# Zero-padded queries for the absorbed keys, class products moved between other scores, one P.V product for three groups, and class-order sums on GpSimd

**Trace summary.** How to read it: one execution, slowest core, us unless ns; L and a number is a source line. 1 busy time by engine, 2 the same in 40 slices (tenths; PEclk the granted TensorE clock), 3 DMA queues, 4 the chain that set the end, 5 groups by cost and what they waited for, 6 DMA issues and landing times.

```text
span 221.2 us, 3989 instructions; the slowest of 8 cores (219.4 to 221.2 us)
## 1 busy us (share of the span) xinstructions
PE 216.2 (98%) x1715; PEld 143.1 (65%) x1715; DVE 94.4 (43%) x193; ACT 80.1 (36%) x135; POOL 2.9 (1%) x15
## 2 busy tenths in 40 slices
PE   8999999999999999999999999999999999999994
PEld 8888777996987768976686867353333333333594
DVE  1699248999499955674754030040010010000233
ACT  4589098966150374531234242310011011000142
POOL 2000000000020000000000000000000000000000
PEclk9988898999899999999999999999889889999999
DMA  6999999999997099999999999999999999998001
GB/s 131 308 330 313 335 341 342 338 334 354 327 347 231 30 280 287 345 335 345 373 338 311 326 347 339 345 342 356 348 345 338 338 344 341 356 326 311 9 3 47
DMA packets 11393, 65.45 MB, mean 296 GB/s; under 512 B 1648, under 2 KB 2800, under 8 KB 3952
## 3 DMA queue, kind: packets, MB, share of 16 engines
q1 hardware_dynamic: 11232, 65.20, 87.7%
q10 hardware_dynamic: 144, 0.00, 0.0%
HBM read 64.94 MB, written 0.26 MB: 295 GB/s over the span
## 4 chain that ended last, share of the span: by engine, by line
PE 96%; DVE 2%; issue 0%; ACT 0%; POOL 0%; POOLq 0%
PE bank L1340 17%; PE bank L1444 14%; PE bank L973 10%; PE bank L975 9%; PE bank L974 9%; PE bank L1041 5%; PE bank L1005 5%; PE bank L1493 3%; PE bank L1130 3%; PE bank L1024 3%; PE bank L1390 2%; PE bank L1214 2%; PE bank L1178 1%; PE bank L1204 1%; PE bank L1194 1%; PE bank L1224 1%
## 5 line engine op out<-in xcount | busy, mean ns | idle before, releaser
L973 PE MATMUL bank<-WX 128*128 128x512 f32 (+2 forms) x112 | 41.4, 370 | 0.0
L975 PE MATMUL bank<-WX 128*128 128x512 f32 (+2 forms) x112 | 39.0, 348 | 0.0
L974 PE MATMUL bank<-WX 128*128 128x512 f32 (+2 forms) x112 | 39.0, 348 | 0.0
L1340 PE MATMUL bank<-arena 128*64 128x512 f32 x136 | 31.1, 606 | 0.0
L973 PEld LDWEIGHTS bank<-WX 128*128 128x128 f32 x112 | 21.7, 193 | 4.1 <-issue 1.9
L975 PEld LDWEIGHTS bank<-WX 128*128 128x128 f32 x112 | 21.6, 193 | 2.7
L974 PEld LDWEIGHTS bank<-WX 128*128 128x128 f32 x112 | 21.7, 194 | 2.3 <-issue 0.3
L1340 PEld LDWEIGHTS bank<-arena 128*64 128x64 f32 x136 | 9.5, 139 | 17.5 <-issue 17.3
L929 DVE TENSOR_TENSOR arena<-bank,arena 128x256 f32<-128x256 f32 x2 | 0.8, 424 | 40.9 <-ACT arena L611 40.9
L1444 PE MATMUL bank<-late,arena 128*64 128x512 f32 x64 | 16.6, 666 | 0.0
L1444 PE MATMUL bank<-arena 128*64 128x512 f32 x64 | 15.4, 629 | 0.0
(11 more groups left out here) (232 smaller groups left out, 290.8 us busy)
## 6 DMA issues: line engine op xcount, KB each, us to landing
arena<-wst SPq DMA_DIRECT2D x42, 1024.0 KB, 16.9
late<-wst SPq DMA_DIRECT2D x14, 1024.0 KB, 12.7
arena<-twos_in SPq DMA_DIRECT2D x2, 1024.0 KB, 12.4
arena<-ones_in SPq DMA_DIRECT2D x3, 512.0 KB, 7.1
arena<-ctab SPq DMA_DIRECT2D x1, 528.0 KB, 16.1
arena<-first SPq DMA_DIRECT2D x2, 256.0 KB, 3.2
arena<-gpost SPq DMA_DIRECT2D x2, 256.0 KB, 8.0
arena<-xo SPq DMA_DIRECT2D x1, 256.0 KB, 11.0
```

The source lines that it names most:

```text
L973: mm(dst, a[0], b[0], start=start, stop=False)
L974: mm(dst, a[0], b[1], start=False, stop=False)
L975: return mm(dst, a[1], b[0], start=False, stop=stop)
L1340: ins = mm(dst[half * OWN:(half + 1) * OWN, :], x, cols_of(n, o, o + 512), start=start, stop=stop)
```

**Starting point.**

| what | value |
|---|---|
| time, median of 3 runs | 225.16 us (225.13 to 225.58) |
| profiled execution: its own time, span of its slowest core | 222.94 us, 221.2 us |
| TensorE busy | 216.2 us (98% of the span) |
| VectorE, ScalarE, GpSimd busy | 94.4, 80.1, 2.9 us |
| DMA | 65.45 MB, mean 296 GB/s |
| 60 to 82 us: TensorE, VectorE, GpSimd busy | 22.00, 19.76, 1.61 us |
| 82 to 101 us: TensorE busy, VectorE busy | 18.14, 11.72 us |
| 101 to 137 us: TensorE busy | 36.00 us |
| 137 to 190 us: TensorE busy, granted clock | 53.00 us, 0.92 and 0.91 |

**Computes.**

```python
# sparse attention: 6 query heads on 2 key heads, 3 groups
o = gi[..., 0:1] * o_c + gi[..., 1:2] * o_s + gi[..., 2:3] * o_w
# dilated attention: three pairs of heads
DIL_PAIRS = ((128, 1), (512, 4), (2048, 16))   # window, step
s = jnp.einsum('bhqd,bhqjd->bhqj', qi, ki) - slope * dist
p, lse = _softmax_masked(s, pos >= 0)
outs.append(jnp.einsum('bhqj,bhqjd->bhqd', p, vi))
```

**Change tried.** The queries of the two far dilated pairs are written by ScalarE into a zeroed buffer `QD`, one block of 128 columns for each pair, with each head's half of the rows and zeros in the other half. `absorb` then needs one matmul of 128 rows by 128 columns where it had two of 64 rows by 64 columns, and the evictions to `AQ` become plain copies. Both groups are absorbed one after the other, and class products 0 and 1 follow the first sparse scores; 2 and 3 follow the second layer of the compression. P.V runs over the three groups in one matmul of 192 columns. GpSimd adds x tiles 0 to 3; VectorE adds tiles 4 to 7, at other places of its program.

```diff
         aQT = take(11 * OWN) -> take(7 * OWN)
...
+            # gpsimd
+            def whole_x(n):
+                if n >= XBUF:
+                    pool.wait_ge(S["class_mm"], n - XBUF + 1)
+                nc.gpsimd.tensor_tensor(XS[n % XBUF].rearrange("p (r j) -> p r j", r=4),
+                                        Xhi[:, n, :].bitcast(fp32).rearrange("p (j r) -> p r j", r=4),
+                                        Xlo[:, n, :].bitcast(fp32).rearrange("p (j r) -> p r j", r=4),
+                                        ALU.add).then_inc(S["whole_set"], 1)
             pool.wait_ge(S["x_lo"], KT)
             pool.wait_ge(S["lev_mm"], 1)
             pool.wait_ge(S["kt_mm"], 2)
+            for n in range(XBUF):
+                whole_x(n)
+            pool.wait_ge(S["whole_set"], XBUF)
             pool.wait_ge(S["r_done"], 1)
...
             # scalar
-            nc.scalar.activation(QT[:, 3:5, :].rearrange("p n (r i) -> p n r i", r=4),
-                                 bank[2][:, 256:384].rearrange("p (n i r) -> p n r i", n=2, r=4), ACT.Copy)
-            for hh in range(2):
-                r = slice(hh * HD, (hh + 1) * HD)
-                ins = nc.scalar.activation(QD[r, :].rearrange("p (r h i) -> p h r i", r=4, h=2)[:, hh],
-                                           bank[2][r, 192:256].rearrange("p (i r) -> p r i", r=4), ACT.Copy)
+            for n in range(NG):
+                for hh in range(2):
+                    r = slice(hh * HD, (hh + 1) * HD)
+                    ins = nc.scalar.activation(QD[r, n, :].rearrange("p (r h i) -> p h r i", r=4, h=2)[:, hh],
+                                               bank[2][r, 192 + n * OWN:192 + (n + 1) * OWN].rearrange("p (i r) -> p r i", r=4), ACT.Copy)
...
+                nc.scalar.activation(AQ[:, g, 0:4, :].rearrange("p k c -> p (k c)"), bank[2 * g][:, :], ACT.Copy).then_inc(S["a_act"], 1)
             absorbed(0)
+            absorbed(1)
             act.wait_ge(S["ch_mm"], 1)
...
-            absorbed(1)
...
             # vector
             lo(P_D0)
-            dve.wait_ge(S["x_lo"], KT)
-            dve.wait_ge(S["kt_mm"], 2)
-            for n in range(XBUF):
-                whole_x(n)
...
             absorbed(0)
+            absorbed(1)
             dve.wait_ge(S["ch_sig"], 1)
...
             score(0)
             score(1)
-            absorbed(1)
+            dve.wait_ge(S["whole_set"], XBUF)
+            whole_x(4)
+            whole_x(5)
             weigh(0)
             weigh(1)
...                                       # c2_ev: copies of the compressed keys and values
-            whole_x(4)
-            whole_x(5)
+            whole_x(6)
+            whole_x(7)
             dve.wait_ge(S["cs_mm"], 1)
...                                       # five operations on the compressed scores
-            whole_x(6)
-            whole_x(7)
             scaled((S["half_done"], 4), DK0, bank[0][:, 0:NEAR], R[:, NEAR0:SEQ])
...
             # tensor, absorb(g)
                 for n in range(KT):
-                    for hh in range(2):
-                        r = slice(hh * HD, (hh + 1) * HD)
-                        ins = mm(bank[2 * g + hh][:, n * OWN:(n + 1) * OWN], cols_of(P_DK, g * DM + n * P, g * DM + (n + 1) * P)[r, :],
-                                 QT[r, 3 + g, :], start=(n == 0), stop=(n == KT - 1), skip_group_check=True)
+                    ins = mm(bank[2 * g + n // 4][:, n % 4 * P:(n % 4 + 1) * P], cols_of(P_DK, g * DM + n * P, g * DM + (n + 1) * P),
+                             QD[:, 1 + g, :], start=True, stop=True)
...
             absorb(0).then_inc(S["a_mm"], 1)
+            pe.wait_ge(S["cmp_ev"], 2)
+            absorb(1).then_inc(S["w_used"], 1)
...
             scores(0)
-            absorb(1).then_inc(S["w_used"], 1)
+            pe.wait_ge(S["a_act"], 2)
+            pe.wait_ge(S["a_dve"], 2)
+            class_scores(0)
+            class_scores(1)
             ready(P_D0)
-            pe.wait_ge(S["a_act"], 1)
...                                       # first rows of P_D0, second layer of the compression
-            pe.wait_ge(S["a_act"], 2)
-            pe.wait_ge(S["a_dve"], 2)
-            class_scores(0)
-            class_scores(1)
+            class_scores(2)
+            class_scores(3)
             rows_job(P_D0, P, bank[1][:, 0:NEAR], NEAR0).then_inc(S["w_used"], 1)
             pe.wait_ge(S["c2_ev"], 1)
...                                       # compressed scores
-            class_scores(2)
-            class_scores(3)
...
-            for u in range(5):
-                add_values(u)
+            pe.wait_ge(S["t_ev"], 6)
+            for b in range(2):
+                for j in range(TT):
+                    for k in range(NKV):
+                        r, c = slice(k * HD, (k + 1) * HD), slice(b * P + k * HD, b * P + (k + 1) * HD)
+                        mm(bank[7][r, 0:NG * OWN].rearrange("p (g t) -> p g t", g=NG), V[:, j, c],
+                           PT[:, b:b + 5:2, j, k * OWN:(k + 1) * OWN], start=(b == 0 and j == 0), stop=False, skip_group_check=True)
...                                       # compressed part of P.V, 12 records
-            add_values(5)
```

More of the change, by code:

```diff
@@ L71 @@
 FREED = (("ad_done", 1), ("hgo_mm", 1), ("vk_mm", 1), ("vk_mm", 1), ("w_used", P_VA + 1), ("w_used", P_VA + 1), ("s_mm", 7),
-         ("vk_mm", 2), ("vk_mm", 2), ("t_mm", 6), ("w_used", P_VB + 1), ("w_used", P_VB + 1), ("pv_done", 6))
+         ("vk_mm", 2), ("vk_mm", 2), ("t_mm", 6), ("w_used", P_VB + 1), ("w_used", P_VB + 1), ("pv_done", 1))
 MIX_ORDER = (6, 7, 0, 1, 2, 3, 4, 5)
@@ L146, in build @@
         bank = [ctx.enter_context(nc.psum_tensor(f"bank{i}", [P, 512], fp32)) for i in range(8)]
-        AW = 40220 + K_W - 320 + OWN + TB_W - 800
+        AW = 40220 + K_W - 320 - OWN + TB_W - 800
         arena = sb("arena", [P, AW], fp32)
@@ L192, in build @@
         aEarly = take(PAN)
-        aQT = take(11 * OWN)
-        QT = view(aQT, 11 * OWN).rearrange("p (n t) -> p n t", t=OWN)
+        aQT = take(7 * OWN)
+        QT = view(aQT, 7 * OWN).rearrange("p (n t) -> p n t", t=OWN)
         QX = view(take(3 * OWN), 3 * OWN).rearrange("p (n t) -> p n t", t=OWN)
@@ L197, in build @@
         T = view(aT, 2 * SEQ).rearrange("p (j t) -> p j t", t=SEQ)
-        HQ, HGT, QD = QT[:, 5:7, :], QT[:, 7:9, :], QT[:, 9:11, :].rearrange("p n t -> p (n t)")
+        HQ, HGT = QT[:, 3:5, :], QT[:, 5:7, :]
         hq = HQ.rearrange("p j t -> p (j t)")
@@ L225, in build @@
         DK0, RC = view(aB + 4608, NEAR), view(aB + 4608 + NEAR, P)
+        QD = view(aB + 5440, NG * P).rearrange("p (n c) -> p n c", c=P)
         XS = [view(o, SEQ) for o in (aB + 4096, aB + 4928, aA + PAN, aA + PAN + SEQ)]
@@ L538, in absorbed @@
                 act.wait_ge(*((S["w_used"], P_DK + 1) if g else (S["a_mm"], 1)))
-                nc.scalar.activation(AQ[:, g].rearrange("p k (r h i) -> p h (k r) i", r=4, h=2)[:, 0],
-                                     bank[2 * g][:, :].rearrange("p (x i) -> p x i", i=16), ACT.Copy).then_inc(S["a_act"], 1)
+                nc.scalar.activation(AQ[:, g, 0:4, :].rearrange("p k c -> p (k c)"), bank[2 * g][:, :], ACT.Copy).then_inc(S["a_act"], 1)
             absorbed(0)
+            absorbed(1)
             act.wait_ge(S["ch_mm"], 1)
             nc.scalar.activation(CHS.rearrange("p b j n -> p (b j n)"), bank[6][:, 0:8 * NC], ACT.Sigmoid).then_inc(S["ch_sig"], 1)
-            absorbed(1)
             def values(i, n):
@@ L599, in _ @@
             values(2, 3)
-            act.wait_ge(S["pv_done"], 6)
+            act.wait_ge(S["pv_done"], 1)
             nc.scalar.activation(MIX[:, 2:5, :], bank[7][:, 0:192].rearrange("p (g t) -> p g t", g=NG), ACT.Copy).then_inc(S["mix_ev"], 1)
@@ L834, in absorbed @@
                 dve.wait_ge(*((S["w_used"], P_DK + 1) if g else (S["a_mm"], 1)))
-                V2.tensor_copy(AQ[:, g].rearrange("p k (r h i) -> p h (k r) i", r=4, h=2)[:, 1],
-                               bank[2 * g + 1][:, :].rearrange("p (x i) -> p x i", i=16)).then_inc(S["a_dve"], 1)
+                V2.tensor_copy(AQ[:, g, 4:8, :].rearrange("p k c -> p (k c)"), bank[2 * g + 1][:, :]).then_inc(S["a_dve"], 1)
             absorbed(0)
+            absorbed(1)
             dve.wait_ge(S["ch_sig"], 1)
@@ L1162, in _ @@
             cmp_job(1, P_C1)
-            units = [(g, b) for g in range(NG) for b in range(2)]
             def scores(u):
@@ L1300, in _ @@
             class_scores(7)
-            mm(bank[7][:, 288:288 + NEAR], QD, DK0, start=True, stop=True).then_inc(S["s_mm"], 1)
+            mm(bank[7][:, 288:288 + NEAR], QD[:, 0, :], DK0, start=True, stop=True).then_inc(S["s_mm"], 1)
             value_tiles(1, (0, 1, 2, 3)).then_inc(S["vk_mm"], 1)
@@ L1362, in _ @@
                     a = g * P + k * OWN
-                    mm(bank[7][k * HD:(k + 1) * HD, g * OWN:(g + 1) * OWN], vcR[0:NCP, k, :], PCT[0:NCP, a:a + OWN],
-                       start=False, stop=False, skip_group_check=True)
```

(4 more changed lines are left out.)

**Estimate beforehand.** TensorE was taken to bound the kernel: 0.9 us of wait, 0.3 us in absorbed keys and 0.3 us in P.V made 1.5 us, less 0.2 us for new small waits. Forecast 223.9 us, range 222.9 to 225.0.

**After the run.** Faster: a run takes 0.52% less time than it did.

The changed kernel took 222.34 us (median of 20 runs) and the kernel before 223.26 us (median of 20 runs, among them the three that had given 225.16 us; the other 17 have a median of 223.04 us). The ratio is 0.9948, 95% interval 0.9924 to 0.9971: faster by 0.52%, or 1.16 us of 223.26.

A forecast was written before the change was run, and what follows sets the result against it.

The forecast's parts named there:

- the base of the sum: Whole kernel: the 225.16 us of before, from which the forecast savings were taken off.
- VectorE's order: Value stage: earlier adds shorten VectorE's chain behind the compressed scores by 2.07 us, saving TensorE's whole 0.9 us wait.
- The margin: Before the value stage's first transposes: VectorE's chain becomes shorter by 2.07 us, more than the 0.9 us wait.
- Absorbed keys: Both absorbed-key groups: 16 records of 128 columns replace 32 of 64, 1.76 us per group for 1.93; about 0.3 us saved.
- P.V: P.V products: 32 records of 192 columns replace 96 of 64, 2.6 us for 2.33 + 0.61; 0.3 us saved.
- GpSimd: Adds of x tiles 0 to 3, from 61.4 us: 2 to 4 us each; at 8.5 us, 228 us total; slower: 0.09.
- To the end: From 137 to 190 us: TensorE shows no idle time, output and MLP panels lie ready, so the gain reaches the end.
- new small waits: Whole kernel: 0.2 us taken off the 1.5 us gain for waits that the change might bring.

**Why the gain was as forecast and the time outside the range.**

**Forecast and result.** I forecast 223.9 us in 222.9 to 225.0, 1.26 us (0.56%) under the 225.16 us of before. The kernel took 222.34 us beside 223.26 for before; the ratio of their runs, 0.9948, makes it 0.52% faster, interval 0.29 to 0.76%. The direction and the size of the gain held; the absolute time did not: it lies 0.56 us below the range.

**The step that failed: the base of the sum.** I took the three-run median of before as the level. The same kernel then gave 223.26 us as the median of 20 runs, and of the 17 that followed those three, 16 took 222.60 to 224.94 us and one 236.29. From 223.26 us the same sum gives 222.0 us, 0.34 us from the time measured. In later runs the kernel gave 215.95 us, where the granted clock was 1.00 and not 0.96. The sign was there: the profiled execution of before, at 222.94 us, lay 2.2 us under the three runs. A range for a time has to hold the spread of the level, and mine held only that of the change. Why the three runs stood so high was not tried.

**Main cause: VectorE's order.** The gain comes mainly from adds that VectorE now makes earlier: they account for 1.03 of the 1.39 us saved between the first absorbed-key product and the second output panel. TensorE had waited 0.9 us for a VectorE product behind two adds of 2.07 us. I said that the new order would take the whole wait away. It did: no such wait after. With the order alone changed in the old kernel (these two adds and two class products moved forward, VectorE still making all eight adds), that stretch fell from 54.97 to 53.94 us, where the whole change gives 53.58, and the kernel became 0.4% faster (0.25 to 0.55%). With the two adds put back late in the changed kernel, TensorE waited 1.9 us and the stretch took 55.51 us.

**The margin: right by luck.** I compared 2.07 us with the wait of 0.9 us, as if 1.2 us were to spare. But the two class products that now stand earlier had filled part of the old wait, and without them the late adds cost 1.9 us. So some 0.2 us was to spare, and by these numbers a VectorE chain longer by more than that would have brought part of the wait back.

**Absorbed keys: mis-sized.** I priced a float32 record of 128 rows by 128 columns by a transpose's, 0.11 us, and so forecast 0.3 us saved over both groups. A record took 3.77 / 32 = 0.118 us, and the groups fell only from 3.86 to 3.77 us. The next product, which no longer follows a product of half the rows, gave back another 0.19 us (1.03 to 0.84). The two together, 0.28 us, come near my 0.3 by luck, for a reason that I had not named; that the product before it is the reason was not tried by itself.

**P.V: right by itself, less in its place.** I said 2.6 us in place of 2.94; it took 2.60. But the dilated products behind it took 1.61 us after 1.46: they now follow a product of 32 rows, as the last group of P.V did before (0.61 us for 16 records, where 80 records had taken 2.33 us). From the first to the second output panel 0.20 us were saved, where I had counted 0.3.

**GpSimd: in time, and worth something that I had not counted.** I estimated 2 to 4 us for an add and gave the move no gain of its own ahead of the stretch. An add took 2.2 to 2.4 us, and the sums were ready long before TensorE wanted them. VectorE lost as much beside GpSimd as it gave away: its eight compression sums went from 4.34 to 8.69 us. But these sums run ahead of the weight panel for the near dilated keys, in time in which VectorE would stand idle if that panel comes late, and the four adds had stood between the panel and the rotated keys that TensorE needs. With the adds back on VectorE the stretch stayed at 53.59 us, yet on one core of eight the panel came late and TensorE waited 1.1 us for the rotated keys; with the panel handed on late on all cores, TensorE waited 1.3 to 2.5 us for them with VectorE's adds and not at all with GpSimd's. How much of the gain in an ordinary run is due to this stays open: at the full clock the whole change measured 0.63% (0.49 to 0.76%), the same without GpSimd's adds 0.40% (0.18 to 0.62%), and the intervals overlap.

**To the end.** I said that the later panels lie ready and the gain would last. From the second output panel to the end core 0 took 85.4 us before and 85.5 after. The 0.2 us that I took off for new small waits were not needed there: the stretch saved 1.39 us of the 1.5 that the terms made, and TensorE has no new wait in it.

**What to carry to other kernels.**

Look first at the waits of the bounding engine: a wait of 0.9 us behind adds that can be made earlier was worth more here than fewer matmul records. Then keep work from standing between a transfer and what waits for it, on every core, since the slowest one sets the time. Price a merged matmul by a row of the same kind and look at the product behind it too; forecast a ratio to the kernel before, and give the absolute time the spread of its level.

**What the runs showed that I had not expected.**

An add on GpSimd held up VectorE's adds by up to its own length: while GpSimd's four adds ran (59.2 to 68.2 us), VectorE made three of its eight sums with both inputs in SBUF, in 1.00, 2.39 and 2.41 us, the last two about the length of a GpSimd add; the shortest of the five behind the adds took 0.63 us. VectorE's reduction beside them took 1.78 us, against 1.81 before. The Trainium skill, "SBUF — State Buffer", section "Who interferes with whom", says that a VectorE instruction with two SBUF inputs contends with a GpSimd instruction that reads SBUF, and that a reduction never does. The trace agrees with both, by the numbers just given.

Behind a wait of 1.9 us for the dilated values, with the two adds late, the granted clock fell on five of eight cores, to 0.50 of full speed (1.2 GHz) between 99 and 101 us on core 3, and the stretch took 1.5 us more there than on core 0; three cores kept 2.4 GHz after the same wait, and from 105 to 190 us all eight had 1.00. Behind a wait of 2.1 us for the rotated keys, with the panel late and VectorE's adds, core 0 fell to 0.50 between 78 and 81 us. Behind the 0.9 us of the kernel before, cores 0 and 3 kept 1.00. What told the five cores from the three was not tried, nor whether the wait alone lowered the clock.
